# Issuing the hidden-activation stores of an MLP from SyncE's queue instead of GpSimd's

**Profiler page.** How to read it: one execution, slowest core, us unless ns; L and a number is a source line. 1 busy time by engine, 2 the same in 40 slices (tenths; PEclk the granted TensorE clock), 3 DMA queues, 4 the chain that set the end, 5 groups by cost and what they waited for, 6 DMA issues and landing times. The chain is left out here.

```text
span 3567.9 us, 42815 instructions
## 1 busy us (share of the span) xinstructions
PE 3401.1 (95%) x16731; PEld 2309.4 (65%) x16731; DVE 2011.1 (56%) x3570; ACT 1270.1 (36%) x2213; POOL 594.0 (17%) x799
## 2 busy tenths in 40 slices
PE   8999899899999999998998999999999997999998
PEld 4666567688778766665676888787784683333333
DVE  3666775877747656666847666476665743000002
ACT  2444333455534334443334555343340621111111
POOL 1222110111200002221100211000010002444443
PEclk9999999999999999999999999999999997999999
DMA  6000462355565460003722444654600316887643
GB/s 230 27 27 26 135 243 75 121 174 180 170 255 192 162 244 27 27 21 109 250 91 78 155 149 151 253 194 172 215 15 0 114 67 237 304 300 256 206 105 118
DMA packets 253813, 524.18 MB, mean 147 GB/s; under 512 B 46160, under 2 KB 115480, under 8 KB 247468
## 3 DMA queue, kind: packets, MB, share of 16 engines
q1 hardware_dynamic: 204316, 338.78, 27.2%
q0 software_dynamic: 47840, 182.01, 14.9%
q10 hardware_dynamic: 1456, 0.66, 0.1%
HBM read 614.13 MB, written 114.82 MB: 204 GB/s over the span
## 5 line engine op out<-in xcount | busy, mean ns | idle before, releaser
L226 PE MATMUL psum<-arena_r,arena_r 128*128 128x512 f32 (+1 forms) x5084 | 1224.8, 394 | 52.1 <-DVE arena_r L2424 20.5
L226 PEld LDWEIGHTS psum<-arena_r,arena_r 128*128 128x128 f32 x5084 | 967.8, 191 | 258.8 <-issue 29.4
L226 PE MATMUL psum<-arena 128*128 128x128 f32 (+8 forms) x3834 | 767.0, 377 | 9.3 <-DVE arena L1248 3.8
L226 PEld LDWEIGHTS psum<-arena 128*128 128x128 f32 (+1 forms) x3834 | 469.9, 192 | 262.6 <-issue 194.8
L4312 PE MATMUL psum<-arena 128*64 128x512 f32 x1536 | 341.2, 596 | 7.6 <-DMA arena<-in_expert_w_gate,be_i 6.8
L2273 ACT ACTIVATE arena_r<-arena 128x1024 fp32r<-128x1024 f32 x192 | 192.8, 1051 | 369.3 <-PE psum L226 313.3
L2424 DVE TENSOR_TENSOR arena_r<-arena,arena_r 128x1024 fp32r<-128x1024 f32 x192 | 225.7, 1219 | 145.4 <-ACT arena_r L2273 145.2
L234 PEld LDWEIGHTS psum<-const,arena 128*128 128x128 f32 (+1 forms) x1439 | 172.5, 156 | 147.7 <-issue 84.8
L269 POOL TENSOR_SCALAR stat<-stat 128x1 f32<-128x1 f32 (+1 forms) x120 | 32.5, 271 | 1379.6 <-ACT arena L1021 363.0
L4444 DVE TENSOR_TENSOR arena<-arena,psum 128x512 f32<-128x512 f32 x24 | 16.5, 687 | 428.8 <-PE psum L4312 428.8
L234 PE MATMUL psum<-const,arena 128*128 128x128 f32 (+1 forms) x1439 | 216.6, 290 | 42.5 <-DVE arena L1818 9.0
(11 more groups left out here) (467 smaller groups left out, 4044.0 us busy)
## 6 DMA issues: line engine op xcount, KB each, us to landing
tmp_hidden<-arena POOLq DMA_DIRECT2D x224, 256.0 KB, 2.6
arena<-tmp_hidden SPq DMA_DIRECT2D x112, 512.0 KB, 5.4
arena<-in_w_mlp_down SPq DMA_DIRECT2D x96, 512.0 KB, 6.2
arena<-in_w_ada SPq DMA_DIRECT2D x36, 1024.0 KB, 7.6
weight_ring<-in_w_mlp_up SPq DMA_DIRECT2D x32, 1024.0 KB, 5.6
tmp_x_res<-arena SPq DMA_DIRECT2D x32, 512.0 KB, 5.9
arena<-in_w_in SPq DMA_DIRECT2D x6, 2048.0 KB, 16.4
arena<-tmp_x_res SPq DMA_DIRECT2D x24, 512.0 KB, 9.0
```

The costliest lines, as they stand in the source:

```text
L226: i = self.nc.tensor.matmul(out, lhs, rhs, start=start and n == 0, stop=stop and n == len(pairs) - 1, skip_group_check=read_between)
```

**Old kernel.**

- median of 3 runs: 3569.19 us (3565.74 to 3570.58)
- the profiled execution's own time: 3569.19 us
- its span, first to last instruction: 3567.9 us
- PE busy: 3401.1 us, 95%
- DVE busy: 2011.1 us, 56%
- ACT busy: 1270.1 us, 36%
- POOL busy: 594.0 us, 17%
- mean granted TensorE clock: 0.974

**Computes.**

```python
for l in range(DEPTH):                                   # DEPTH = 2
    mod = (cond @ w_ada[l] + b_ada[l])[:, None, :]       # D_MODEL = 1024, 6 * 1024 columns
    shift_a, scale_a, gate_a, shift_f, scale_f, gate_f = jnp.split(mod, N_MOD, axis=-1)
    ...
    h = rms_norm(x) * (1.0 + scale_f) + shift_f
    x = x + gate_f * (jnp.square(jax.nn.relu(h @ w_mlp_up[l])) @ w_mlp_down[l])
```

**Modification.** The seven stores of a chunk are issued by SyncE. Their DMA goes over SyncE's hardware queue instead of GpSimd's software queue, and `pool_up_chunks` is gone. The stores are merged into SyncE's list: for chunk n first the two late stores of chunk n - 1, then the modulation unit n, the store of u11, the load of the up weights of chunk n + 2, and then the stores of s3, u22, s1 and s2. The loads of turn 0 of the down projection now stand inside chunk 15, behind its u11 store; all of chunk 15's stores stand ahead of turn 1's loads.

```diff
-def pool_hidden(k, l, kind, n):
-    k.nc.gpsimd.dma_start(k.d["hidden"][n, KINDS.index(kind)], hidden_place(k, kind, n)).then_inc(*hidden_stored(k, kind).dma(l, n))
+def sp_hidden(k, l, kind, n):
+    k.nc.sync.dma_start(k.d["hidden"][n, KINDS.index(kind)], hidden_place(k, kind, n)).then_inc(*hidden_stored(k, kind).dma(l, n))

-def pool_up_late(k, l, n):
-    S_, E = k.S, k.pool
+def sp_up_late(k, l, n):
+    S_, E = k.S, k.sp
     E.wait_ge(S_.up_act.at("u21", l, n))
-    pool_hidden(k, l, "21", n)
+    sp_hidden(k, l, "21", n)
     E.wait_ge(S_.up_dve.at("s4", l, n))
-    pool_hidden(k, l, "s4", n)
+    sp_hidden(k, l, "s4", n)

-def pool_up_chunks(k, l):
...
 def sp_up_chunks(k, l):
     S_, E = k.S, k.sp
     for n in range(FFC):
+        if n > 0:
+            sp_up_late(k, l, n - 1)
         if l + 1 < DEPTH:
             sp_ada_unit(k, l + 1, n)
+        E.wait_ge(S_.up_act.at("u11", l, n))
+        sp_hidden(k, l, "11", n)
         if n + 2 < FFC:
             E.wait_ge(S_.up_dve.at("low", l, n, 4), S_.up_act.at("high", l, n, 4))
             sp_up(k, l, n + 2)
-    sp_down(k, l, 0)
+        if n == FFC - 1:
+            sp_down(k, l, 0)
+        E.wait_ge(S_.up_dve.at("s3", l, n))
+        sp_hidden(k, l, "s3", n)
+        E.wait_ge(S_.up_act.at("u22", l, n))
+        sp_hidden(k, l, "22", n)
+        E.wait_ge(S_.up_dve.at("s1", l, n))
+        sp_hidden(k, l, "s1", n)
+        E.wait_ge(S_.up_dve.at("s2", l, n))
+        sp_hidden(k, l, "s2", n)
+    sp_up_late(k, l, FFC - 1)
...
 def pool_ff(k, l):
...
-    pool_up_chunks(k, l)
```

**Estimate beforehand.** PE, busy 95% of the span, was taken to bound the kernel. From 3569.2 us, +44 for stalls, +19 for the clock and -10 at the borders gave 3622 us, range 3590 to 3645.

**After the run.** Run time went up by 1.7%.

The changed kernel takes 3627.15 us (median of 4 runs, 3623.72 to 3632.14) against 3567.47 us before: a ratio of 1.0168, 95% interval 1.0150 to 1.0185, 60 us slower. The prediction was 3622 us, with a range of 3590 to 3645.

What follows compares the result with a forecast made beforehand.

Steps and rivals of the forecast that it cites:

- The place and the mechanism: Layer 0 up projection: unit's load issued only after s4, exposing its latency on DVE and stalling PE before product 7.
- Rival D: Store queues: the choice matters to nothing PE waits for, so no change, 3569 us; chance 0.04.
- The size of the stall: Layer 0 chunks: DVE 4.8 us late, PE stalls 3.0 us in chunks 1 to 14, about 2.0 in 15; +44 us.
- The room of 1.8 us: Before product 7: DVE's "mid" could end 1.8 us later before PE had to wait.
- Rival C: Layer 0 chunks: DVE's idle time swallows the late unit, PE does not stall, 3559 us; chance 0.07.
- before product 4 as predicted: Chunk 15: DVE's order was to push product 4 by about 2.0 us.
- The clock: PE after the new stalls: matmuls at 1.2 GHz, costing 1.7 us after three in four of 15 stalls; +19 us.
- Rival A: Layer 0 chunks: PE stalls but the clock holds, 3603 us; chance 0.27.
- Rival B: Layer 0 chunks: load lands in 5.6 us, clock falls each time, 3659 us; chance 0.14 including a milder form.
- The border: Up to down projection: stores ahead of turn 1's loads shorten PE's gaps and clock loss, 4.8 + 5.0 us; -10 us.
- the prediction's own sign of an error: Border: forecast wrong if another wait of several us replaced the one there.

Runs made afterwards that it cites:

- the one with the unit first: Changed kernel, but SyncE issues the modulation unit's load ahead of the two late stores of the chunk before: 3558.23 us, ratio 0.9973 to the kernel before.
- the border undone: Kernel issuing the unit's load ahead of the late stores, with loads of down-projection turns 1 and 2 moved ahead of the last two stores: 3577.11 us.
- the load between the stores: Changed kernel with the unit's load between the u21 store and the wait for s4 of the chunk before: 3560.32 us, ratio 0.9970.
- The filled stall: Changed kernel plus 8 matmuls on constants ahead of product 7 in chunks 1 to 15 of layer 0: 3603.07 us, ratio 1.0090.
- the wait alone: Kernel before, stores left on GpSimd, with SyncE waiting for s4 of the chunk before ahead of the unit's bias and load: 3634.64 us, ratio 1.0187.
- the load ahead of the s4 store: Changed kernel with the unit's bias and load issued behind the wait for s4 but ahead of its store: 3620.13 us, ratio 1.0151.

**Why the prediction was right, and where it was off.**

**The place and the mechanism: right.** The unit's load behind s4 is the whole slowdown. Moving it back removes it with the stores where the change put them, and adding only its wait makes it with the stores where they were. Rival D, that the choice of queue changes nothing, is true of the chunk stores taken alone (the stretch of the up projection is the same to 0.1 us) and false of the change, which also reordered the list. The rule of DMA: Bandwidth & Descriptors (the Trainium skill, section Issuing engines are not separate DMA queues), that another issuer only saves sequencer time, agrees with that stretch. At the border, where one store had to land among eight loads, its place in the order mattered: 8 us between the kernel before and the one with the unit first, and 19 us between that one and the border undone, a good part of it SyncE's own issuing of the loads (5.1 us in layer 0).

**The size of the stall: right.** 42.7 us of added idle time on PE against 44; DVE starts a unit 5.06 us after s4 against 5.25. The room of 1.8 us in front of product 7 was tested by the load between the stores: 1.0 us of lateness cost nothing. Rival C, that DVE's idle time swallows it, falls: DVE idled 4.6 us per chunk and PE stalled all the same, because that idle time lies ahead of s4. In chunk 15 the stall of 2.13 us came before product 7, and not before product 4 as predicted, whose own wait shrank from 1.62 to 0.87 us.

**The clock: right in kind, mis-sized.** The term was 19 us (1.7 us after three of four stalls) and measured 28.8 us in the profiled execution: the clock fell after all 15 stalls and each cost 1.9 us. The filled stall gives 24 us between medians. Rival A, a clock that holds, falls, and its price was near: with the stalls filled, and so with the clock held at 14 of 15, the kernel took 3603.07 us, and A was put at 3603. That the two agree to the microsecond is chance: A took 10 us off for the borders, where the kernel with the unit first gains 8 in all, and it put 44 us on the stall, where this kernel's stretch grew by 46.7. Rival B's landing of 5.6 us did not come; its fall of the clock each time did. TensorE: Matmul & The Clock Gate (the Trainium skill, section HAM oscillation) would have every turn restart slow, 25 us; the trace of the changed kernel agrees with that rule rather than with my three in four, though the waits that page describes are of some 3 to 5 us and these of 2.1 to 3.9. It is no rule without exception here: with the wait alone 14 of 15 stalls were followed by the low clock, and with the load ahead of the s4 store 12 of 15. What decides it the runs leave open.

**The border: the wait right, the sizes off, right in layer 1 by luck.** Together -10 was predicted; the distance between the two timelines shrinks by 2.4 us in layer 0 and by 4.9 us in layer 1. The 4.9 against 5.0 is luck: the gap gave 2.0 us and not 3.0, and the clock about 2.9 and not 2. Turn 1's operands came later than worked out: with S the end of s4 (2307.71 us), the first load is issued 1.0 us behind it and not 0.5, ACT starts at S + 5.1 and not 4.5, and the last low part is ready at S + 11.5 and not 10.7. So the prediction's own sign of an error, another wait of several us in place of the one at the border, came true in part (ACT's 6.36 us).

In layer 0 the gap of 3.40 us is gone, but not for the reason forecast. It is gone with the stores on GpSimd too, as the 2.6 us gap just ahead of turn 0, which had left the clock at 1.00, is now followed by matmuls at 1.2 GHz (0.64 over gap and work), which draw turn 0 out. I had counted the clock's recovery there and not that another gap beside it could lose it. As that run gives back 2.7 us at this border, the 2.4 us can't be put down to the stores. Without the stalls the kernel with the unit first shows what their order is worth: 8 us between the medians, with 1.13 us of the gap in layer 0 left.

**The sum.** In the profiled execution 42.7 + 28.8 - 2.4 - 4.9 = 64.2 of 65.6 us; the other 1.4 us are small shifts elsewhere. The terms predicted were 44, 19 and -10, so what was mis-sized is the clock's term, by 10 us, and the border's, by 3 us; the stall was 1 us too high. Between medians it is 60 against the 53 predicted.

**What to carry to other kernels.**

A list that one engine issues in order is part of the schedule: before a store is merged into it, ask what its wait will now hold up, and whether a prefetch stands behind it. A prefetch that waits for the work right ahead of its own use is no prefetch. When a stall of 2 to 4 us recurs on TensorE, price the clock with it, about two thirds of the stall again here, and remember that a stall in one place may also cost the clock after a gap that used to be free.

**What the runs showed of the hardware that was not expected.**

Eight fillers of 1.95 us in all, in stalls of about 3 us, kept TensorE at 2.4 GHz in 14 of 15 cases and gave back 24 us. The length of a gap alone does not say whether the clock falls: in one kernel it held after 2.34 us and fell after 2.32 us and, before, it fell after 2.10 us and held after 2.60 us. A 256 KB store issued behind eight 512 KB loads on SyncE's queue took 10.9 us to land, and issued from GpSimd's queue against the same loads 9.5 us; with no such loads ahead of it a store from SyncE lands in 2.0 us.
